# The first norm's conditioning summed on TensorE, lot by lot, between the products of the rows

## The chip, the cores and the metric

The kernel runs on one core of one Trainium2 chip. The metric is the device time of one execution in microseconds (us). TensorE (PE) multiplies, VectorE (DVE) and ScalarE (ACT) work elementwise, GpSimd (POOL) issues some transfers, SyncE (SP) issues most of them.

## The reference, cut to what matters

```python
def reference(x, c, ada_w, ada_b, ...):
    cond = silu(c)                                # (1, 1024)
    for l in range(2):
        mod = cond @ ada_w[l] + ada_b[l]          # 9 vectors of 1024 for each layer
        sh1, sc1, g1, sh2, sc2, g2, sh3, sc3, g3 = split(mod, 9)
        h = rmsnorm(x, ffn1_norm_g[l]) * (1 + sc1) + sh1
        x = x + 0.5 * g1 * swiglu(h, ffn1_w_in[l], ffn1_w_out[l])
        h = rmsnorm(x, mix_norm_g[l]) * (1 + sc2) + sh2
        x = x + g2 * token_mixing(h, ...)         # band attention, gated DeltaNet, sliding window
        h = rmsnorm(x, ffn2_norm_g[l]) * (1 + sc3) + sh3
        x = x + 0.5 * g3 * swiglu(h, ffn2_w_in[l], ffn2_w_out[l])
    return rmsnorm(x, final_norm_g)
```

There are 512 tokens of 1024 channels, and all is float32. The change bears on the first norm of layer 0 alone, and on `sh1` and `sc1` (2048 sums of 1024 products each), which it needs.

## The kernel before, in words

Channels lie on the 128 partitions, in KD = 8 tiles ("rows" here) of 512 tokens: `x[:, k, :]` is row k, 256 KB. A "unit" is 128 output columns of a weight matrix. Its weights (`raw`, 512 KB) come by a transfer on SP's queue into one of four buffers; ScalarE copies them, rounded, into `wh` (`split`, L918) and VectorE subtracts to get the rest `wl` (L1223). The activations are split in the same way into `uh` and `ul`. A unit is then 8 rows of three products of 128x512 in one PSUM bank: `wh` by `uh`, `wl` by `uh`, `wh` by `ul` (`unit`, L418). `wh` and `wl` have two buffers, so the split of unit n + 2 waits until unit n is multiplied.

Every engine has its own instruction stream, written out in order; semaphores tie them together, and an engine that waits holds all that stands behind the wait. Transfers are issued in order too.

The start: SP issues the conditioning vector, broadcast to all partitions (`cond`, 512 KB), two lots of `ada_w` (a lot is two reads of 512 KB: the weights of 128 outputs of shift, and of scale, transposed), then `x` (2 MB), the constants, and the other six lots; then it goes on to `raw`. ScalarE applies silu to `cond` and squares the rows of x (L927), GpSimd adds the squares (L380). TensorE sums over partitions with one-column products (`norm`, L452 and L456), ScalarE takes the root (L937), VectorE the reciprocal (L1239), and TensorE spreads it over the partitions (L461). Meanwhile VectorE computes the 16 groups of 128 sums: each is one SCALAR_TENSOR_TENSOR with an accumulator over 128x1024 (L1678, `ada`). In `norm` VectorE adds the bias (`mod`, L1245), makes `scale_eff` (L1247), splits units 0 and 1, and writes `t_buf` = x * scale_eff * root (L1260), row by row; ScalarE adds the shift and rounds (`uh`, L946), VectorE subtracts (`ul`, L1266).

The first two units of a norm are multiplied row by row, as rows become ready. `first_pair` (L438) has KD + LAG = 11 steps: step s does row s of unit 0 and row s - 3 of unit 1, in program order, waiting for `uh` and, ahead of the third product, for `ul`. From unit 2 on, all units go through `unit` (L418). Later conditioning sums go on in the same way on VectorE beside the products, from `ada_raw`, whose transfers GpSimd issues.

## Time and profile before

| | |
|---|---|
| median of 3 runs | 2467.81 us (2467.02 to 2468.46) |
| the profiled execution | 2468.16 us |
| its span, first to last instruction | 2466.5 us |
| busy: PE, DVE, ACT, POOL | 2376.0, 1267.9, 871.3, 93.3 us |
| moved by DMA | 319.27 MB |
| SP's first twelve issues (`cond`, two lots, `x`, constants) | 0.89 to 6.97 us |

Times in the trace are us from the span's start. A "busy" PE includes the pipelined ends of products, so two of them overlap in the records: the distance from start to start tells the pace, not the duration. Idle time of an engine is put down to what ended it (`<-`). A float32 product is recorded as two MATMUL records; a product of split operands as one.

### The profile page before, as it was taken

What the parts mean: (1) busy time and instruction counts of PE and PEld (TensorE: products, weight loads), DVE (VectorE), ACT (ScalarE), POOL (GpSimd) and SP (SyncE); (2) the same over time, 40 slices, a digit from 0 to 9 for tenths busy, and PEclk for the clock granted to TensorE, in tenths of its full rate; (3) what the DMA queues carried; (4) which work ended last, traced back from release to release, by engine and by line L of the source; (5) the groups of instructions that cost most, each with busy time, mean ns of one, the idle gap of its engine ahead of it and who ended that gap; (6) DMA issues with size and microseconds to landing.
All of it is one profiled execution on the core that took longest, in us unless ns stands there. A gap on an engine that the chain in (4) does not pass through costs nothing.

```text
span 2466.5 us, 35088 instructions
## 1 busy us (share of the span) xinstructions
PE 2376.0 (96%) x13428; PEld 1920.0 (78%) x13428; DVE 1267.9 (51%) x1659; ACT 871.3 (35%) x1232; POOL 93.3 (4%) x165
## 2 busy tenths in 40 slices
PE   4999999999999999999999999999999999999998
PEld 3888887777667878888878888877776777888887
DVE  6554556554365654433355545565445565543333
ACT  3431233332355444222344222344224553432222
POOL 2110010000000000000000000000000000000000
PEclk9999999999999999999999999999999999999999
DMA  7564563222223434432235646522222242343231
GB/s 288 195 212 147 186 210 99 86 71 88 79 69 123 155 102 145 162 102 96 100 111 196 209 140 198 194 77 73 78 87 70 102 162 98 124 159 125 85 107 64
DMA packets 93063, 319.27 MB, mean 129 GB/s; under 512 B 11856, under 2 KB 12240, under 8 KB 92832
## 3 DMA queue, kind: packets, MB, share of 16 engines
q1 hardware_dynamic: 57888, 215.87, 26.0%
q0 software_dynamic: 21248, 76.79, 9.6%
q10 hardware_dynamic: 13824, 25.17, 2.9%
q8 instruction: 73, 1.20, 0.2%
q14 instruction: 30, 0.25, 0.0%
HBM read 303.11 MB, written 14.68 MB: 129 GB/s over the span
## 4 chain that ended last, share of the span: by engine, by line
PE 91%; DVE 4%; ACT 3%; issue 1%; DMA 1%; SPq 0%; ACTq 0%; DVEq 0%
PE PS L418 76%; PE PS L865 3%; PE PS L438 3%; PE PS L634 3%; DVE ada L1678 1%; ACT sco L1110 1%; DVE wl L1223 0%; DMA ada<-in_ada_w_dram 0%; PE PS L535 0%; PE PS L797 0%; PE PS L642 0%; PE PS L809 0%; PE PS L841 0%; ACT wh L918 0%; PE PS L754 0%
## 5 line engine op out<-in xcount | busy, mean ns | idle before, releaser
L1223 DVE TENSOR_TENSOR wl<-raw,wh 128x1024 fp32r<-128x1024 f32 (+2 forms) x360 | 466.1, 1295 | 790.7 <-ACT wh L918 790.5
L418 PE MATMUL PS<-uh,wh 128*128 128x512 f32 x2144 | 855.7, 399 | 3.9 <-DVE ul L1643 2.2
L418 PE MATMUL PS<-uh,wl 128*128 128x512 f32 x2144 | 836.5, 390 | 0.0
L418 PE MATMUL PS<-ul,wh 128*128 128x512 f32 x2144 | 835.9, 390 | 0.0
L918 ACT ACTIVATE wh<-raw 128x1024 fp32r<-128x1024 f32 (+2 forms) x360 | 401.4, 1116 | 901.1 <-PE PS L418 883.2
L418 PEld LDWEIGHTS PS<-uh,wh 128*128 128x128 f32 x2144 | 403.1, 188 | 103.6 <-issue 12.3
L418 PEld LDWEIGHTS PS<-uh,wl 128*128 128x128 f32 x2144 | 403.0, 188 | 85.1
L418 PEld LDWEIGHTS PS<-ul,wh 128*128 128x128 f32 x2144 | 403.5, 188 | 83.9 <-issue 4.3
L418 PE MATMUL PS<-hh,wh 128*128 128x512 f32 x704 | 273.9, 389 | 0.0
L418 PE MATMUL PS<-hl,wh 128*128 128x512 f32 x704 | 273.9, 389 | 0.0
L418 PE MATMUL PS<-hh,wl 128*128 128x512 f32 x704 | 273.9, 389 | 0.0
L1274 DVE SCALAR_TENSOR_TENSOR ada_raw<-ada_raw,cond 128x1024 f32<-128x1024 f32 x144 | 172.2, 1218 | 0.1
L394 POOL DMA_DIRECT2D ada_raw<-in_ada_w_dram x144 | 76.3, 530 | 2149.8 <-DVE ada_raw L1274 2138.5
L418 PEld LDWEIGHTS PS<-hh,wh 128*128 128x128 f32 x704 | 132.2, 188 | 27.5
L418 PEld LDWEIGHTS PS<-hh,wl 128*128 128x128 f32 x704 | 132.2, 188 | 27.4
L418 PEld LDWEIGHTS PS<-hl,wh 128*128 128x128 f32 x704 | 132.2, 188 | 27.3
L963 ACT ACTIVATE hh<-h 128x512 f32 (+1 forms) x88 | 55.6, 632 | 177.7 <-DVE h L1310 177.7
L1314 DVE TENSOR_TENSOR hl<-h,hh 128x512 f32 (+1 forms) x88 | 60.9, 692 | 78.9 <-ACT hh L963 78.9
L1296 DVE SCALAR_TENSOR_TENSOR x<-PS,gate_eff,x 128x512 f32<-128x512 f32 x80 | 59.6, 746 | 19.9 <-PE PS L418 19.9
L1067 ACT ACTIVATE Ym<-PS 128x512 f32<-128x512 f32 x20 | 12.0, 598 | 155.0 <-PE PS L634 155.0
L927 ACT ACTIVATE sq<-x 128x512 f32<-128x512 f32 x49 | 30.8, 630 | 101.0 <-DVE x L1296 94.6
L1310 DVE TENSOR_TENSOR h<-silu_s,PS 128x512 f32<-128x512 f32 x88 | 59.8, 680 | 0.0
(230 smaller groups left out, 1829.8 us busy)
## 6 DMA issues: line engine op xcount, KB each, us to landing
raw<-in_ffn_in_dram SPq DMA_DIRECT2D x176, 512.0 KB, 3.5
ada_raw<-in_ada_w_dram POOLq DMA_DIRECT2D x144, 512.0 KB, 3.8
raw<-in_mix_in_dram SPq DMA_DIRECT2D x88, 512.0 KB, 3.5
raw<-in_ffn_out_dram SPq DMA_DIRECT2D x32, 768.0 KB, 4.5
raw<-in_ffn_out_dram SPq DMA_DIRECT2D x32, 640.0 KB, 3.8
g_in<-gates_dram ACTq DMA_DIRECT2D x48, 256.0 KB, 3.1
ada<-in_ada_w_dram SPq DMA_DIRECT2D x16, 512.0 KB, 11.0
raw<-in_mix_up_dram SPq DMA_DIRECT2D x16, 512.0 KB, 4.2
```

Source lines behind the costliest of these rows:

```text
L394: e.dma_start(ada_raw[:, j, :], a["ada_w"][u]).then_inc(ada_in[j].sem, 16)
L418: mm = e.matmul(PS[:, bank, :], w[:, j % 2, k * P:(k + 1) * P], v[:, k, :], start=(k == 0 and w is wh and v is xh), stop=(k == K - 1 and w ...
L438: mm = e.matmul(PS[:, banks[j], :], w[:, j, k * P:(k + 1) * P], v[:, k, :], start=(k == 0 and w is wh and v is uh), stop=(k == KD - 1 and ...
L634: mm = e.matmul(PS[r, bank, ts * CHUNK:(ts + 1) * CHUNK], lhs[r, ts, :], ident_c[r, :] if rhs is None else rhs[r, ts, :], start=True, stop ...
L865: mm = e.matmul(PS[:, 3 * (d % 2) + b, :], w[:, d % 2, k * P:(k + 1) * P], v[:, k, :], start=(k == ks[0] and w is wh and v is oh), stop=(k ...
L918: e.activation(wh[:, j % 2, 0:K * P], raw[:, j, 0:K * P], ACT.Copy).then_inc(hi_ready.sem, 1)
L963: e.activation(dst, h32[:, j // 2, :], ACT.Copy).then_inc(hh_done.sem, 1)
L1223: TTo(wl[:, j % 2, 0:K * P], raw[:, j, 0:K * P], wh[:, j % 2, 0:K * P], ALU.subtract)\
L1274: STT(out=ada_raw[:, j, :], in0=ada_raw[:, j, :], scalar=1.0, in1=cond[:, :], op0=ALU.mult, op1=ALU.mult, accum_out=ada_sum[:, bass.ds(u, ...
L1296: STT(out=x[:, d, :], in0=PS[:, bank, :], scalar=gate_eff[:, d:d + 1], in1=x[:, d, :], op0=ALU.mult, op1=ALU.add).then_inc(x_done.sem, 1)
L1310: TTo(h32[:, j // 2, :], silu_s[:, j // 2, :], PS[:, 2 + j // 2, :], ALU.mult)\
L1314: TTo(hl[:, slot, :].rearrange("p a n -> p (a n)"), h32[:, j // 2, :], hh[:, slot, :].rearrange("p a n -> p (a n)"), ALU.subtract).then_in ...
```

## The change

TensorE computes the first norm's sums. The weights are laid out anew on the host (`ada_first`: a lot is one read of 1 MB), the conditioning is also read as a column per row (`cond_k`, 128x8), and a lot k is 16 products: for each of the 8 rows of the contraction and for each half h of the lot's outputs, `cond_k`'s column, broadcast to 64 columns, against 128x128 of the weights. Each half goes to one half of the PSUM partitions, so every partition holds the sums of 64 shift outputs and of 64 scale outputs in its row. VectorE picks each partition's own sum out with the identity `ident_c` and an accumulator, two instructions of 128x64 a lot. TensorE does lot 0 between the norm's sums and the spread of the root, lot 1 after the spread, and lot s + 1 ahead of the products of step s of `first_pair`.

The normalised rows `xn` no longer hold the scale. ScalarE makes the shift and the scale of a row (one column each), then `uh` and, unrounded, `first_t`; VectorE subtracts. `x`, in four transfers, comes first on SP's queue, then the constants, and the lots are interleaved with the weights of units 0 to 3; the broadcast `cond`, which later sums need, comes last, and ScalarE's silu of it stands behind the last row. The adds of squares go from GpSimd to VectorE. TensorE starts with 20 products (`WAKE`) of the ones matrix, whose result nothing reads. GpSimd's table loads wait for unit 3's weights. All other norms stay as they were.

```diff
--- before.py
+++ after.py
@@ -40,6 +40,7 @@
 RAW = 4
 UNITS = 180
 LAG = 3
+WAKE = 20
 SUB = 60
 MIX = SUB
 M_C, M_A, M_IN = 8, 31, 44
...
@@ -144,12 +147,13 @@
         gate_hold = place("gate_hold", [P, SEQ], F32)
         ssq = place("ssq", [P, SEQ], F32)
         sq = place("sq", [P, 2, SEQ], F32)
+        first_t = [gate_hold[:, :], ssq[:, :], sq[:, 0, :], sq[:, 1, :]]
         h32 = place("h32", [P, 2, SEQ], F32, A0 + 57344)
         silu_s = place("silu_s", [P, 2, SEQ], F32, A0 + 61440)
         hh = place("hh", [P, KMAX, SEQ], F32R, A0)
         hl = place("hl", [P, KMAX, SEQ], F32R, A0 + KMAX * 2048)
         t_buf = place("t_buf", [P, 4, SEQ], F32, A0 + 49152)
-        ada0 = place("ada0", [P, 16, KD * P], F32, A0)
+        ada0 = place("ada0", [P, ADA_LOTS, KD, 2, P], F32, A0)
         oh = place("oh", [P, KD, SEQ], F32R, A0)
         ol = place("ol", [P, KD, SEQ], F32R, A0 + 16384)
         W0 = A0 + 32768
...
@@ -198,7 +204,12 @@
         cond_in = sig("cond_in")
         cond_done = sig("cond_done")
         layer_in = sig("layer_in", 16 * 5)
-        x_in = sig("x_in")
+        x_in = [sig(f"x_in{j}") for j in range(KD // 2)]
+        xn_done = sig("xn_done")
+        first_mods = sig("first_mods")
+        cond_k_in = sig("cond_k_in")
+        mean_in = sig("mean_in")
+        ada0_mm = sig("ada0_mm")
         ada0_in = [sig(f"ada0_in{j}") for j in range(ADA_LOTS)]
         ada_in = [sig(f"ada_in{j}") for j in range(2)]
         ada_step = sig("ada_step", ADA_LAYER, ADA_FIRST)
@@ -309,21 +320,18 @@
 
         @block.sync
         def _(e):
-            e.dma_start(cond[:, :], a["c"].broadcast_to([P, KD * P])).then_inc(cond_in.sem, 16)
-
-            def ada_lot(lot):
-
-                for v in (lot, KD + lot):
-                    e.dma_start(ada0[:, v, :], a["ada_w"][v]).then_inc(ada0_in[lot].sem, 16)
-            ada_lot(0)
-            ada_lot(1)
-            e.dma_start(x[:, :, :], a["x"]).then_inc(x_in.sem, 16)
-            for t, src in ((ident, "ident"), (ones_mean, "ones_mean"), (eps, "eps"), (final_g, "final_g"),
-                           (ada_b, "ada_b")):
+            e.dma_start(ones_mean[:, :], a["ones_mean"]).then_inc(mean_in.sem, 16)
+            for j in range(KD // 2):
+                e.dma_start(x[:, 2 * j:2 * j + 2, :], a["x"][:, 2 * j:2 * j + 2, :]).then_inc(x_in[j].sem, 16)
+            e.dma_start(cond_k[:, :], a["c_k"]).then_inc(cond_k_in.sem, 16)
+            e.dma_start(ident_c[:, :], a["ident_c"]).then_inc(consts_in.sem, 16)
+            for t, src in ((eps, "eps"), (ident, "ident"), (ada_b, "ada_b"), (final_g, "final_g")):
                 e.dma_start(t[:, :], a[src]).then_inc(consts_in.sem, 16)
             e.dma_start(norm_g[:, :, :], a["norm_g"]).then_inc(consts_in.sem, 16)
-            for lot in range(2, ADA_LOTS):
-                ada_lot(lot)
+
+            def ada_lot(lot):
+
+                e.dma_start(ada0[:, lot, :, :, :], a["ada_first"][lot]).then_inc(ada0_in[lot].sem, 16)
 
             def load(l, m, j, src, K):
 
@@ -336,7 +344,18 @@
                 def ffn(first, name):
                     m0 = first // RAW
                     for half, F in enumerate(F_HALF):
-                        with e.Fori(0, F // 2) as i:
+                        start = l == 0 and first == 0 and half == 0
+                        if start:
+
+                            for j in range(4):
+                                if j < 2:
+                                    ada_lot(j)
+                                elif j == 2:
+                                    for lot in range(2, ADA_LOTS):
+                                        ada_lot(lot)
+                                load(0, 0, j, a[name + "_in"][j], KD)
+                            e.dma_start(cond[:, :], a["c"].broadcast_to([P, KD * P])).then_inc(cond_in.sem, 16)
+                        with e.Fori(1 if start else 0, F // 2) as i:
                             for j in range(4):
                                 load(l, m0 + i, j, a[name + "_in"][l * 44 + F_HALF[0] * 2 * half + 4 * i + j], KD)
                         m0 += F // 2
@@ -373,17 +392,11 @@
         @block.gpsimd
         def _(e):
 
-            for d in range(1, KD - 1):
-                e.wait_ge(sq_done.sem, d + 1)
-                if d >= 2:
-                    e.wait_ge(ssq_done.sem, d - 1)
-                e.tensor_tensor(ssq[:, :], ssq[:, :], sq[:, d % 2, :], ALU.add).then_inc(ssq_done.sem, 1)
-
-            for lot in range(ADA_LOTS):
-                e.wait_ge(ada0_in[lot].sem, 32)
+
+            e.wait_ge(arrived[3].sem, 16)
 
             for t, src in ((tri, "tri"), (same_chunk, "same_chunk"), (tri_c, "tri_c"), (later_c, "later_c"),
-                           (ident_c, "ident_c"), (rot, "rot"), (cos, "cos"),
+                           (rot, "rot"), (cos, "cos"),
                            (sin, "sin"), (c_mask, "c_mask"), (a_mask, "a_mask")):
                 e.dma_start(t[:, :], a[src]).then_inc(tables_in.sem, 16)
             e.dma_start(level_mask[:, :, :], a["level_mask"]).then_inc(tables_in.sem, 16)
@@ -404,8 +417,6 @@
 
         @block.tensor
         def _(e):
-            e.wait_ge(consts_in.sem, 16 * 6)
-
             def unit(l, n, j, K, bank, xh, xl, waits=None, ks=None):
 
                 ks = range(K) if ks is None else ks
@@ -420,11 +431,25 @@
                 if ks[-1] == K - 1:
                     mm.then_inc(unit_done.sem, 1)
 
+            def first_sums(k):
+
+
+                e.wait_ge(ada0_in[k].sem, 16)
+                if k >= 2:
+                    e.wait_ge(ada_step.sem, 2 * (k - 1))
+                for kt in range(KD):
+                    for h in range(2):
+                        mm = e.matmul(PS[64 * h:64 * h + 64, 4 + k % 2, 0:P], cond_k[:, kt:kt + 1].broadcast_to([P, 64]),
+                                      ada0[:, k, kt, h, :], start=(kt == 0), stop=(kt == KD - 1))
+                mm.then_inc(ada0_mm.sem, 1)
+
             def first_pair(l, n, banks, s):
 
 
 
                 for step in range(KD + LAG):
+                    if (l, s) == (0, 0) and 1 <= step < KD - 1:
+                        first_sums(step + 1)
                     for j, k in ((0, step), (1, step - LAG)):
                         if not 0 <= k < KD:
                             continue
@@ -456,11 +481,16 @@
                     mm = e.matmul(PS[:, 6, t:t + 1], sq[:, 1, t * P:(t + 1) * P], ones_mean[:, 0:1],
                                   start=False, stop=t == TT - 1)
                 mm.then_inc(norm_mm.sem, 1)
+                if (l, s) == (0, 0):
+                    e.wait_ge(cond_done.sem, 1)
+                    first_sums(0)
                 e.wait_ge(rstd_done.sem, rstd_done.at(l, s + 1))
                 for t in range(TT):
                     mm = e.matmul(PS[:, 6, t * P:(t + 1) * P], rstd_tok[:, t:t + 1].broadcast_to([P, P]), ident[:, :],
                                   start=True, stop=True)
                 mm.then_inc(rstd_mm.sem, 1)
+                if (l, s) == (0, 0):
+                    first_sums(1)
 
             def ffn(l, s, first):
                 base_f = 22 * (s // 2)
...
@@ -875,6 +905,11 @@
                             e.wait_ge(ml_done.sem, ml_done.at(l, k + 1))
                         unit(l, n, j, KD, 6 + j % 2, uh, ul, m_there if j == 0 else None)
 
+
+            e.wait_ge(mean_in.sem, 16)
+            for _ in range(WAKE):
+                e.matmul(PS[:, 3, 0:P], ones_mean[:, :], ones_mean[:, :], start=True, stop=True)
+            e.wait_ge(consts_in.sem, 16 * 6)
             for l in range(DEPTH):
                 norm(l, 0)
                 ffn(l, 0, 0)
@@ -1196,15 +1231,44 @@
                     e.wait_ge(x_done.sem, x_done.at(l, out_index(l, 1, 0, d) + 1))
                     square(l, 1, d)
 
+            e.sem_inc(hi_ready.sem, RAW)
+            e.wait_ge(cond_k_in.sem, 16)
+            e.activation(cond_k[:, :], cond_k[:, :], ACT.Silu).then_inc(cond_done.sem, 1)
+            for d in range(KD):
+                e.wait_ge(x_in[d // 2].sem, 16)
+                square(0, -1, d)
+            e.wait_ge(consts_in.sem, 16 * 6)
+            e.activation(warm[:, 0:1], eps[:, 0:1], ACT.Sqrt)
+            root(0, 0)
+
+            def first_row(k):
+
+                e.wait_ge(ada_step.sem, 2 * k + 2)
+                e.activation(mod[:, k:k + 1], ada_sum[:, k:k + 1], ACT.Identity, bias=ada_b[:, k:k + 1])\
+                    .then_inc(first_mods.sem, 1)
+                e.wait_ge(mod_done.sem, 1)
+                e.activation(scale_eff[:, k:k + 1], ada_sum[:, KD + k:KD + k + 1], ACT.Identity,
+                             scale=norm_g[:, 0, k:k + 1], bias=scale_0[:, k:k + 1]).then_inc(first_mods.sem, 1)
+                e.wait_ge(first_mods.sem, 2 * k + 2)
+                e.wait_ge(xn_done.sem, k + 1)
+                if k >= 4:
+                    e.wait_ge(ul_done.sem, k - 3)
+                e.activation(uh[:, k, :], xn[k][:, :], ACT.Identity, scale=scale_eff[:, k:k + 1], bias=mod[:, k:k + 1])\
+                    .then_inc(uh_done.sem, 1)
+                e.activation(first_t[k % 4], xn[k][:, :], ACT.Identity, scale=scale_eff[:, k:k + 1],
+                             bias=mod[:, k:k + 1]).then_inc(t_done.sem, 1)
+
+            split(0, 0, 0, 0, KD)
+            first_row(0)
+            split(0, 0, 0, 1, KD)
+            for k in range(1, KD):
+                first_row(k)
+            e.sem_inc(mods_done.sem, 1)
             e.wait_ge(cond_in.sem, 16)
             e.activation(cond[:, :], cond[:, :], ACT.Silu).then_inc(cond_done.sem, 1)
-            e.sem_inc(hi_ready.sem, RAW)
-            e.wait_ge(x_in.sem, 16)
-            for d in range(KD):
-                square(0, -1, d)
-            e.wait_ge(consts_in.sem, 16 * 6)
             for l in range(DEPTH):
-                norm(l, 0, 0)
+                if l:
+                    norm(l, 0, 0)
                 ffn(l, 0, 0, False)
                 norm(l, 1, SUB)
                 mixing(l)
...
@@ -1671,15 +1735,50 @@
 
             for s in (lo_ready, unit_done, silu_done, h_done, x_done, in_done, mg_used):
                 e.sem_inc(s.sem, s.credit)
-            e.wait_ge(cond_done.sem, 1)
-            for lot in range(ADA_LOTS):
-                e.wait_ge(ada0_in[lot].sem, 32)
-                for v in (lot, KD + lot):
-                    STT(out=ada0[:, v, :], in0=ada0[:, v, :], scalar=1.0, in1=cond[:, :], op0=ALU.mult,
-                        op1=ALU.mult, accum_out=ada_sum[:, v:v + 1]).then_inc(ada_step.sem, 1)
+            for d in range(KD):
+                add_square(0, -1, d)
             e.wait_ge(consts_in.sem, 16 * 6)
+
+            STT(out=scale_0[:, :], in0=ada_b[:, KD:2 * KD], scalar=1.0, in1=norm_g[:, 0, :], op0=ALU.add, op1=ALU.mult)\
+                .then_inc(mod_done.sem, 1)
+            inverse_root(0, 0)
+
+            def first_sums(k):
+
+
+                e.wait_ge(ada0_mm.sem, k + 1)
+                for part in range(2):
+                    v = KD * part + k
+                    STT(out=ada0[:, k, 0, part, 0:CHUNK], in0=PS[:, 4 + k % 2, part * CHUNK:(part + 1) * CHUNK], scalar=1.0,
+                        in1=ident_c[:, :], op0=ALU.mult, op1=ALU.mult, accum_out=ada_sum[:, v:v + 1])\
+                        .then_inc(ada_step.sem, 1)
+
+            def normed(k):
+
+                TTo(xn[k][:, :], x[:, k, :], PS[:, 6, :], ALU.mult).then_inc(xn_done.sem, 1)
+
+            def first_lo(k):
+
+                e.wait_ge(uh_done.sem, k + 1)
+                e.wait_ge(t_done.sem, k + 1)
+                TTo(ul[:, k, :], first_t[k % 4], uh[:, k, :], ALU.subtract).then_inc(ul_done.sem, 1)
+
+            split(0, 0, 0, 0, KD)
+            e.wait_ge(rstd_mm.sem, 1)
+            first_sums(0)
+            normed(0)
+            split(0, 0, 0, 1, KD)
+            normed(1)
+            for k in range(1, KD):
+                first_sums(k)
+                first_lo(k - 1)
+                if k + 1 < KD:
+                    normed(k + 1)
+            first_lo(KD - 1)
+            e.wait_ge(cond_done.sem, 2)
             for l in range(DEPTH):
-                norm(l, 0, 0)
+                if l:
+                    norm(l, 0, 0)
                 ffn(l, 0, 0, False)
                 norm(l, 1, SUB)
                 mixing(l)
@@ -1715,6 +1814,10 @@
     o["x"] = _cols(i["x"].reshape(SEQ, D_MODEL)).transpose(0, 2, 1)
     o["c"] = i["c"].reshape(1, D_MODEL)
 
+
+    first = i["ada_w"][0, :, 0:2 * D_MODEL].reshape(KD, P, 2, KD, 2, CHUNK)
+    o["ada_first"] = np.ascontiguousarray(first.transpose(3, 1, 0, 4, 2, 5)).reshape(KD, P, KD, 2, P)
+    o["c_k"] = _cols(i["c"].reshape(D_MODEL))
     o["ada_w"] = np.ascontiguousarray(i["ada_w"].transpose(0, 2, 1)).reshape(-1, P, D_MODEL)
     o["ada_b"] = _cols(i["ada_b"].reshape(6 * 3 * D_MODEL))
     o["norm_g"] = _cols(np.stack([i["ffn1_norm_g"], i["mix_norm_g"], i["ffn2_norm_g"]], 1).reshape(6, D_MODEL))
```

In lines left out, buffers (`scale_0`, `cond_k`, `first_t`, `xn`) are placed and `ada0` takes the new layout. There too, waits for `tables_in` count 10 instead of 11, since `ident_c` moved to SP's queue, and `consts_in` counts the same six.

## Rows read from the trace of the kernel before

**Rows 1.** The page: the chain that ended last, by engine.

```profile
PE 91%; DVE 4%; ACT 3%; issue 1%; DMA 1%; SPq 0%; ACTq 0%; DVEq 0%
```

**Rows 2.** The chain that ended last, 0 to 130 us: start, us, what.

```profile
7.51 11.49 DMA ada<-in_ada_w_dram
...
19.02 18.35 DVE ada L1678 x24
...
41.93 13.38 PE PS L438 x48
55.31 74.85 PE PS L418 x330
```

**Rows 3.** Stretch 20 to 30: length, busy of each engine, PEclk, DMA share, GB/s.

```profile
20.00:30.00 10.00, 1.60 (x8) 1.63 (x8) 10.00 (x11) 2.01 (x4) 7.82 (x4) 1.00 1.02 408
```

**Rows 4.** Timeline of the start: start, us, engine, line, operation [idle before].

```profile
0.88 1.28 ACT L1200 ACT_TABLE_LOAD   x1 [0.88 <-PEq L1789]
...
15.55 0.63 ACT L927 ACTIVATE ssq<-x 128x512 f32<-128x512 f32 x1 [9.13 <-DMA x<-in_x_dram]
...
16.78 11.47 POOL L380 TENSOR_TENSOR ssq<-ssq,sq 128x512 f32<-128x512 f32 x6 [16.19 <-ACT sq L927]
...
28.40 1.84 PE L452 MATMUL PS<-ones_mean,ssq 128*128 128x1 f32 x8 [28.40 <-POOL ssq L380]
...
30.10 1.84 PE L456 MATMUL PS<-ones_mean,sq 128*128 128x1 f32 x8
...
33.49 1.99 ACT L918 ACTIVATE wh<-raw 128x1024 fp32r<-128x1024 f32 x2
...
38.11 2.08 PE L461 MATMUL PS<-ident,rstd_tok 128*128 128x128 f32 x8 [6.17 <-DVE rstd_tok L1239]
```

**Rows 5.** Groups of VectorE by line and shape: count, busy us, mean ns.

```profile
L1223 DVE TENSOR_TENSOR wl<-raw,wh 128x1024 fp32r<-128x1024 f32 x296 | 362.0, 1224 | 573.8 <-ACT wh L918 573.8
...
L1235 DVE TENSOR_TENSOR ssq<-ssq,sq 128x512 f32<-128x512 f32 x36 | 25.0, 694 | 25.1 <-ACT sq L927 25.1
...
L1643 DVE TENSOR_TENSOR ul<-up_m,uh 128x512 fp32r<-128x512 f32 x16 | 11.0, 685 | 0.2
...
L1528 DVE SCALAR_TENSOR_TENSOR st<-st,egl,PS 128x64 f32<-128x64 f32 x32 | 7.6, 278 | 23.4 <-PE PS L719 23.4
L1274 DVE DVE_READ_ACCUMULATOR ada_raw<-ada_raw,cond x92 | 7.6, 82 | 0.0
```

**Rows 6.** Timeline of TensorE about one run of L850.

```profile
757.04 0.40 PE L418 MATMUL PS<-uh,wl 128*128 128x512 f32 x1
757.36 1.09 PE L850 MATMUL PS<-pT,v_tok 128*64 128x128 f32 x16
758.39 0.50 PE L418 MATMUL PS<-uh,wh 128*128 128x512 f32 x1
758.73 0.40 PE L418 MATMUL PS<-ul,wh 128*128 128x512 f32 x1
```

**Rows 7.** Timeline of TensorE in the first pair of units.

```profile
42.92 0.63 PE L438 MATMUL PS<-ul,wh 128*128 128x512 f32 x1
43.35 0.63 PE L438 MATMUL PS<-uh,wh 128*128 128x512 f32 x1
...
45.91 0.44 PE L438 MATMUL PS<-uh,wh 128*128 128x512 f32 x1
```

**Rows 8.** Groups of ScalarE by line and shape.

```profile
L946 ACT ACTIVATE uh<-t_buf,mod 128x512 fp32r<-128x512 f32 x48 | 34.1, 721 | 39.6 <-DVE t_buf L1260 39.6
...
L1017 ACT ACTIVATE sc<-sc 128x16 f32<-128x16 f32 x2 | 0.4, 216 | 0.0
```

**Rows 9.** Stretches with waits of TensorE, columns as in rows 3.

```profile
410.20:412.00 1.80, 1.80 (x4) 1.42 (x5) 1.80 (x3) 0.94 (x2) 0.00 (x0) 0.50 0.69 262
684.00:688.00 4.00, 1.40 (x6) 0.60 (x6) 3.87 (x5) 2.71 (x5) 0.00 (x0) 0.96 0.00 0
784.00:788.00 4.00, 2.67 (x30) 2.19 (x27) 1.56 (x2) 3.60 (x6) 0.00 (x0) 1.00 0.30 89
```

7 lines of the change are left out of this document (5 added, 2 removed).

## The prediction

> **What bounds the kernel now.** I read the page first. TensorE is busy 2376.0 of 2466.5 us and carries 91% of the chain that ended last [rows 1]. The two layers are therefore priced by TensorE's own stream, and the change leaves that stream alone. What it can move is the start, so I read the chain of its first 130 us next [rows 2]. A DMA wait for lots of the conditioning weights leads to 24 entries of L1678 on VectorE (18.35 us), then come the split of weights, the norm, and at 41.93 the first product of the rows. The first pair of units takes 13.38 us, and at 55.31 unit 2 starts (L418). From there TensorE runs on with hardly a wait. **So one number decides: when unit 2 starts. It is 55.31 us now, and each us later is a us on the time.**
>
> Two views limit the start. The stretches say that the DMA engines are full (408 GB/s, share 1.02) [rows 3], and the timeline says what arrives when and how long the norm's pieces take [rows 4].
>
> **The first part: what arrives, and the norm.** x is read as landed at 15.55 [rows 4], behind 4.7 MB: the broadcast conditioning (0.5), four 512 KB reads of weights (2.1) and x (2.1). At 0.408 MB/us that is 11.6 us, so 3.9 us lie ahead of the stream. In the new order only 2.2 MB (the ones matrix and x, in four parts) have to be in: 3.9 + 5.3 = 9.2 us. The small conditioning (`cond_k`) is queued behind x, and ScalarE waits for it ahead of all squares: 9.6 us, with its activation 9.9. The squares are 0.63 us each [rows 4], and the adds move from GpSimd (six in 11.47 us [rows 4]) to VectorE at 0.69 us [rows 5]. Two squares and six adds with hand-overs of 0.1 us: the last add ends at 15.6. The norm's 16 matmul records follow. They took 28.40 to 31.94 before, 3.54 us with the clock down [rows 4]. The 20 `WAKE` products end near 10.4 by my estimate and TensorE idles for 5 us after them, so I take 3.54 again: 19.3 us. The table load for the root (1.28 us before [rows 4]) is hidden by the squares and these sums. Without that cover it would cost 1.3 us. Where the stall on the weights goes, what is late next is the chain from the root to the rows.
>
> **What TensorE has to sum.** One lot is 16 float32 products of 64 columns by 128, in two halves of the array in turn, and the trace has two records for each: 32. Before, L850 has this very form: 16 records start in 757.36 to 758.39, 64 ns each [rows 6]. A lot is 32 x 0.064 = 2.05 us. The change of tile shape costs as well. The record before starts 0.32 us ahead and the next one after takes 0.34, against 0.23 between two of the rows' products [rows 6], so 0.2 a lot: 2.25 us. That is at 2.4 GHz. With the clock at 1.2 GHz the rows' products start 0.43 us apart instead of 0.23 [rows 7]. In 410.2 to 412 such a stretch has the granted clock 0.50 [rows 9]; at the start the column says 1.00 throughout, so there I go by spacing. A cold lot is then an estimated 4.1 us.
>
> The nearest row says 64 ns a record. The Trainium skill ("TensorE: Matmul & The Clock Gate", "Back-to-back issue gap") gives some 81 ns as the sustained gap of a weight load and a product of 128 columns. By it a lot would be an estimated 2.6 us and the kernel some 3.5 us slower than my sum. The trace's own 64 ns decides.
>
> **The first row.** TensorE does lot 0 from 19.1, cold (4.1 us), to 23.3, though the reciprocal of the root is there by 20, and then the spread of the root (2.08 cold [rows 4], about 1 where the clock has risen): 24.3. VectorE then has two summing steps of 128x64. The nearest row in form is L1528 at 0.28 us, and 0.08 reads the sum [rows 5]; as they overlap, 0.48 for the two (0.36 to 0.7 as bounds, the upper from L1643). `normed(0)` takes 0.68: 25.5. ScalarE has two one-column steps inside that, then `uh` (0.72 [rows 8]) at 26.4 and the same again for `first_t` at 27.0.
>
> Here the written order costs: ScalarE splits unit 1 (1.0 us [rows 4]) only after `first_row(0)`, 28.0. VectorE has `split` of unit 1 ahead of `normed(1)`, `first_sums(1)` and `first_lo(0)`, so all three are queued behind that wait: 1.22 + 0.64 + 0.48 + 0.69 [rows 5], 31.0 us. Row 0's third product waits for this `ul`. Row 0 is done at 31.6; before, its third product started at 42.92 and the next at 43.35 [rows 7]. The start gives 11.7 us.
>
> **The steps after it.** In step s TensorE sums lot s+1, multiplies row s of unit 0, and from step 3 also row s-3 of unit 1. The sums are added work of 6 x 2.25 = 13.5 us that VectorE did before while TensorE was idle. There is a wait too: `first_lo(s)` stands on VectorE behind `first_sums(s+1)`, so behind the lot that TensorE has just summed. From the lot's end: 0.2 pipe, 0.1 hand-over, 0.45 steps, 0.69 `first_lo`, 0.13 to TensorE = 1.55 us, of which row s's first two products cover 0.45. Then 0.23 for the third product and 0.68 for unit 1's row. A step is 2.05 + 0.1 + 1.55 + 0.23 + 0.68 = 4.6 us, and 3.9 without unit 1's row. A lot of 1 MB lands every 2.6 us [rows 3], lot 7 at an estimated 33.3, so the DMA no longer binds and TensorE does. ScalarE needs about 1.9 us a step (two steps of 0.22, two of 0.72 [rows 8]) and VectorE 1.7; TensorE covers both.
>
> **The queues.** SP has twelve issues ahead of lot 0, as many as before lot 2 now (0.89 to 6.97 us); only x's four are large, and lot 0 lands near 12.6, well ahead of 19.1. Units 2 and 3 land at an estimated 35 and 36, the big conditioning at 37, long before their use near 61. GpSimd's table loads wait for unit 3's weights instead of the lots, and the 512 KB loads of later conditioning queue behind them, some 3 us later than before; VectorE first wants those beside unit 2's work, which is itself 9 us later. All this is priced at nothing; if it had no such cover it would be those 3 us.
>
> Before row 0's third product TensorE has idled nearly 4 us but for two products, and an idle time of 2.6 us (1.40 busy of 4 in 684 to 688) was enough to bring the clock down to 0.96 of that stretch [rows 9]. So step 1 starts cold: 5.7 instead of 3.9. Within the later steps TensorE is busy 3.4 of 4.6 us, 73%; a stretch with 2.67 of 4 held 1.00 [rows 9]. I take them as warm.
>
> Sum: 31.6 + 5.7 (step 1) + 3.9 (step 2) + 4 x 4.6 (3 to 6) + 2.1 (step 7) + 3 x 0.68 (8 to 10) = 63.7 us. At the seam ScalarE now runs the big conditioning's activation (table load 1.28 [rows 4], and about 1.0, as long as a split) ahead of the split for unit 2. It ends near 1 us after unit 0 is done; split and subtraction (1.0 + 1.22) then end some 0.8 us after unit 1 does. **Unit 2 starts at 64.5 against 55.31: +9.2 us.** The profiled execution took 2468.16 for a span of 2466.5, and the median of the runs is 2467.81. The same +9.2 on the median gives 2477.0 us. 0.2% (4.9 us) is about what a measurement of this kernel tells from no change, so this is slower, by 0.37%.
>
> **Bounds.** The norm's start may be 1 us off either way (how 32-byte rows land is in no row). The summing steps' bounds shift a step by -0.1 to +0.2, 1.2 us over six. The rise of the clock took 4.0 us from 41.93 here [rows 2, 7]; a sooner or later rise moves 1 us. With these the forecast's own range is +7 to +12.
>
> **Rivals.**
> - *The clock is up from lot 0 on.* Then lot 0 takes 2.05 instead of 4.1, the root's spread 0.3 less, step 1 loses its 1.8: unit 2 at 60.3, +5.0 us, 2472.8. For it: `WAKE` is there and the lots are dense. Against: 5 us without work ahead of the norm, and the norm's own records are 1-column ones that ran cold before [rows 4]. It decides if neither idle time brings the clock down. Chance 17%, half of it within 0.2%.
> - *The clock stays or falls back in the steps.* All six cold: steps of 6.1 and 7.4 us, unit 2 at 81, +26; half of them, about +13 to +17. For it: each step has a gap of 1.1 us. Against: 2.67 of 4 was enough [rows 9], and cold steps are 90% busy and should warm the clock. [...] Chance 13%.
> - *Not slower: a lot costs TensorE half.* If all records of the two halves overlapped fully with the next pair, at 32 ns, six lots save 6.2 and lot 0 about 2: unit 2 at 56.3, +1.0, 2468.8. It decides below about 1.4 us a lot. Against: the same form ran at 64 ns [rows 6]. Chance 10%, a third of it with enough luck elsewhere for a gain.
> - The forecast: 60%.
>
> Range with 8 in 10: from +4 (most of the warm case) to +16 (the light half of the cold one): 2471.5 to 2484. Faster 0.05 (the last rival's luck, and a mistake in the order), same 0.15, slower 0.80.
>
> **What the profile after would show.** Right: x landed near 9.5, the norm's sums ending near 19; lots of 32 records in about 2.05 us; `ul` of row 0 ready near 31; steps of 4.6 us, each with TensorE waiting for `ul` about 1.1 us; unit 2 at 62 to 67 with no weight DMA in the chain after 20 us. Wrong: a lot under 1.5 us or over 2.5; steps paced by DMA at 2.6 us; products 0.43 us apart inside steps 3 to 6; or any difference after unit 2 starts.

## The result, and the profile after

The changed kernel takes 2475.23 us (median of 8 runs, 2472.52 to 2477.39), the kernel before 2468.09 (8 runs, 2467.02 to 2470.08): +7.1 us, a ratio of 1.0028 with a 95% interval of 1.0019 to 1.0037. It is slower, where 2477.0 was forecast and 1.0037. The profiled execution has a span of 2475.4 us. One execution of the kernel before, of 4007.91 us with a mean granted clock of 0.56, is left out of all comparisons.

The chain that ended last, in order of time (start, us, what), answers to [rows 2]:

```profile
3.23 6.48 DMA cond_k<-in_c_k_dram
...
31.46 2.99 PE PS L442 x32
...
43.67 1.92 PE PS L442 x32
...
61.22 78.94 PE PS L429 x347
```

Unit 2 (L429 now) starts at 61.22 us instead of 55.31, so the start of the kernel accounts for 5.9 us. Between 31.46 and 52 the chain is TensorE's lots (L442), VectorE's subtraction, and the rows' products (L463); no transfer is in it after 9.71, when `cond_k` is there. VectorE's picks (L1752) stand in it between lot and subtraction. From 54.4 on it is ScalarE's: row 7's shift, scale and `first_t`, the table load and the silu of the broadcast conditioning, and the split for unit 2. Where TensorE doesn't wait, as at 55.31 before, the chain's entry is the end of the product ahead and the first record starts 0.16 us sooner; from record to record the start is 6.1 us later.

The timeline of the start (start, us, engine, line, operation) answers to [rows 4]:

```profile
2.78 6.40 PE L911 MATMUL PS<-ones_mean 128*128 128x128 f32 x40 [2.78 <-DMA ones_mean<-in_ones_mean_dram]
...
15.84 1.84 PE L477 MATMUL PS<-ones_mean,ssq 128*128 128x1 f32 x8 [6.66 <-DVE ssq L1299]
...
19.31 3.68 PE L442 MATMUL PS<-ada,cond_k 128*64 128x128 f32 x32
...
22.92 1.36 PE L489 MATMUL PS<-ident,rstd_tok 128*128 128x128 f32 x8
...
26.35 0.47 PE L463 MATMUL PS<-uh,wh 128*128 128x512 f32 x1 [0.17 <-ACT uh L1256]
...
26.82 1.04 ACT L953 ACTIVATE wh<-raw 128x1024 fp32r<-128x1024 f32 x1
27.89 1.23 DVE L1287 TENSOR_TENSOR wl<-raw,wh 128x1024 fp32r<-128x1024 f32 x1 [2.59 <-ACT wh L953]
...
29.92 0.69 DVE L1764 TENSOR_TENSOR ul<-gate_hold,uh 128x512 fp32r<-128x512 f32 x1
...
30.66 0.80 PE L463 MATMUL PS<-ul,wh 128*128 128x512 f32 x1 [3.61 <-DVE ul L1764]
...
31.39 3.04 PE L442 MATMUL PS<-ada,cond_k 128*64 128x128 f32 x32
```

The waking (L911) ends at 9.18, and TensorE then has nothing until 15.84. The norm's sums take 3.5 us as before, lot 0 takes 3.61. Row 0's first product is there at 26.35, but its third waits 3.61 us for `ul`: ScalarE's split of unit 1 starts at 26.82, VectorE's at 27.89, and the subtraction behind them at 29.92. One step later on (L442 is a lot, L463 the rows' products, L1764 the subtraction):

```profile
43.60 1.97 PE L442 MATMUL PS<-ada,cond_k 128*64 128x128 f32 x32
...
45.49 0.50 PE L463 MATMUL PS<-uh,wh 128*128 128x512 f32 x1
...
45.91 0.69 DVE L1764 TENSOR_TENSOR ul<-gate_hold,uh 128x512 fp32r<-128x512 f32 x1
...
46.65 0.50 PE L463 MATMUL PS<-ul,wh 128*128 128x512 f32 x1 [0.42 <-DVE ul L1764]
...
47.77 1.97 PE L442 MATMUL PS<-ada,cond_k 128*64 128x128 f32 x32
...
61.22 0.47 PE L429 MATMUL PS<-uh,wh 128*128 128x512 f32 x1 [0.64 <-DVE wl L1287]
```

From one lot to the next it is 4.17 us, of which the lot takes 1.89 to the next product's start; and the third product waits 0.42 us for the `ul` that VectorE writes after it has picked the new sums.

The granted clock (column after POOL's), in stretches of the changed kernel; columns as in [rows 3]:

```profile
9.00:13.00 4.00, 0.18 (x2) 0.00 (x0) 1.77 (x3) 2.79 (x6) 0.00 (x0) 1.00 1.06 403
13.00:15.00 2.00, 0.00 (x0) 0.00 (x0) 1.69 (x3) 1.50 (x4) 0.00 (x0) 0.53 1.01 422
15.00:23.00 8.00, 7.16 (x49) 6.84 (x49) 2.17 (x4) 3.31 (x5) 0.00 (x0) 0.50 1.02 422
...
30.00:34.00 4.00, 3.34 (x29) 2.90 (x31) 1.21 (x3) 2.09 (x4) 0.00 (x0) 0.57 0.99 406
38.00:56.00 18.00, 15.89 (x155) 11.26 (x156) 7.25 (x29) 9.97 (x20) 5.42 (x11) 1.00 0.26 79
```

The level is 2.4 GHz in 9 to 13 us although TensorE has stopped at 9.18 (the column says 1.00 from 0 on, but the waking's records start 0.21 us apart at first and 0.11 us at the end, so the level was 1.2 GHz when they began). Then it is 1.2 GHz until it has worked through lot 0, and again 1.2 GHz for most of 30 to 34, after the wait for row 0's `ul`. From 34 on it stays up, with TensorE 88% busy by its records.

What follows unit 2 was forecast as unchanged. It took 2475.4 - 61.22 = 2414.2 us in this execution, where the one before had 2466.5 - 55.31 = 2411.2. The last section comes back to these 3 us.

### The profile page after: what moved, and what is told of

Its sections match the earlier page's. It is cut to its first block, busy times and chain, and to the rows that moved or that the text cites. A ratio compares the mean times of both kernels' runs of the same rounds, so it can differ in the third digit from the quotient of the medians.

```text
span 2475.4 us, 35697 instructions
## 1 busy us (share of the span) xinstructions
PE 2403.9 (97%) x13724; PEld 1941.2 (78%) x13724; DVE 1251.1 (51%) x1664; ACT 870.8 (35%) x1249; POOL 81.6 (3%) x158
## 4 chain that ended last, share of the span: by engine, by line
PE 91%; DVE 4%; ACT 3%; issue 1%; DMA 0%; SPq 0%; DVEq 0%; ACTq 0%
PE PS L429 76%; PE PS L895 4%; PE PS L664 3%; PE PS L463 2%; PE PS L442 1%; ACT sco L1145 1%; PE PS L565 0%; PE PS L827 0%; PE PS L839 0%; PE PS L672 0%; ACT wh L953 0%; DVE wl L1287 0%; DVE t_buf L1324 0%; PE PS L489 0%; PE PS L871 0%
## 5 line engine op out<-in xcount | busy, mean ns | idle before, releaser
L429 PE MATMUL PS<-uh,wh 128*128 128x512 f32 x2144 | 855.3, 399 | 4.4 <-DVE ul L1707 2.0
L429 PE MATMUL PS<-uh,wl 128*128 128x512 f32 x2144 | 836.1, 390 | 0.0
L429 PE MATMUL PS<-ul,wh 128*128 128x512 f32 x2144 | 835.9, 390 | 0.0
L429 PEld LDWEIGHTS PS<-uh,wh 128*128 128x128 f32 x2144 | 403.0, 188 | 104.6 <-issue 13.4
L429 PEld LDWEIGHTS PS<-uh,wl 128*128 128x128 f32 x2144 | 402.8, 188 | 85.2
L429 PEld LDWEIGHTS PS<-ul,wh 128*128 128x128 f32 x2144 | 403.2, 188 | 83.8 <-issue 4.3
L429 PE MATMUL PS<-hh,wh 128*128 128x512 f32 x704 | 273.9, 389 | 0.0
L429 PE MATMUL PS<-hl,wh 128*128 128x512 f32 x704 | 273.9, 389 | 0.0
L429 PE MATMUL PS<-hh,wl 128*128 128x512 f32 x704 | 273.9, 389 | 0.0
L429 PEld LDWEIGHTS PS<-hh,wh 128*128 128x128 f32 x704 | 132.1, 188 | 27.5
L429 PEld LDWEIGHTS PS<-hl,wh 128*128 128x128 f32 x704 | 132.1, 188 | 27.5
L429 PEld LDWEIGHTS PS<-hh,wl 128*128 128x128 f32 x704 | 132.1, 188 | 27.4
```

The costliest lines, as they stand in the source:

```text
L429: mm = e.matmul(PS[:, bank, :], w[:, j % 2, k * P:(k + 1) * P], v[:, k, :], start=(k == 0 and w is wh and v is xh), stop=(k == K - 1 and w ...
```

## The experiments

Each profile gives the start of unit 2, which says what the start is worth, and the rest of the span. There are twelve experiments with eleven kernels (that of 10 is that of 3 again). The first eight ran once, so that of them the start of unit 2 is the measure, and the last four in five rounds against the kernel before. The starts are the chain's, as above. The ratios are those of the record and differ from the quotients of the medians by up to 0.0003.

| kernel | unit 2 starts | span | time, ratio to before |
|---|---|---|---|
| before | 55.31 | 2466.5 | |
| changed | 61.22 | 2475.4 | 1.0028 (1.0019 to 1.0037) |
| no waking | 60.98 | 2474.8 | one run |
| waking of 60 | 59.43 | 2471.5 | one run |
| splits first | 56.87 | 2465.5 | one run |
| subtraction first | 58.66 | 2475.8 | one run |
| short sums (incomplete sums) | 52.63 | 2463.7 | one run |
| all lots on VectorE | 57.59 | 2467.6 | one run |
| TensorE's order, all edits | 54.17 | 2467.4 | one run |
| mixed | 59.59 | 2476.3 | one run |
| mixed, second | 53.97 | 2463.7 | 1.0006 (0.9997 to 1.0015) |
| splits first, timed | 56.79 | 2465.5 | 1.0005 (0.9996 to 1.0015) |
| TensorE's order, tuned | 51.78 | 2465.7 | 0.9994 (0.9985 to 1.0003) |
| mixed, third | 47.81 | 2456.7 | 0.9971 (0.9961 to 0.9980) |

**1. Is the waking worth anything?**

```diff
-WAKE = 20
+WAKE = 0
```

> The changed kernel with WAKE = 0: the 20 products of the ones matrix are left out, nothing else. In the changed kernel they ran from 2.78 to 9.18 us, and the norm's sums at 15.84 ran at the cold pace all the same (1.70 us for 8 records to start). Theory A (the waking is lost before anything uses it): the norm's 16 records still take 3.5 us, lot 0 still about 3.6 us, unit 2 starts within 0.7 us of 61.22. Theory B (the waking brings the clock up sooner in lot 0): lot 0 and the spread of the root run cold to the end, 4.1 and 2.1 us, and unit 2 starts 1 us or more later, at 62.3 or beyond.

Unit 2 starts at 60.98. The lot that follows the norm takes what it took (19.02 to 22.63, 3.61 us), the spread 1.35. Theory A: the 20 products bring nothing. Unit 2 is 0.24 us sooner; the norm's sums begin 0.29 us sooner already (15.55), and one run doesn't say whether the waking costs that.

**2. Waking until the norm begins.**

```diff
-WAKE = 20
+WAKE = 60
```

> WAKE = 60 instead of 20, nothing else: 120 records, by the pace of the changed kernel (40 records in 6.4 us, the later ones 0.107 us apart) ending near 17.7, about 2 us after the last add of squares at 15.7. Theory A (the start is paced by a cold clock): the norm's sums, lot 0 and the spread run warm, 1.9 + 1.9 + 1.1 us instead of 3.5 + 3.6 + 1.3, which saves 3.5 us; the 2 us by which the products overrun come off it: the spread of the root starts near 21.5 instead of 22.92, unit 2 near 59.8. Theory B (ScalarE's root and the split bound that stage): the spread starts within 0.3 us of 22.92, and unit 2 stays at 61.2.

The timeline of TensorE:

```profile
8.82 9.32 PE L911 MATMUL PS<-ones_mean 128*128 128x128 f32 x82
17.98 0.95 PE L477 MATMUL PS<-ones_mean,ssq 128*128 128x1 f32 x8
...
19.75 1.97 PE L442 MATMUL PS<-ada,cond_k 128*64 128x128 f32 x32
21.65 1.16 PE L489 MATMUL PS<-ident,rstd_tok 128*128 128x128 f32 x8
...
29.19 0.50 PE L463 MATMUL PS<-ul,wh 128*128 128x512 f32 x1 [3.61 <-DVE ul L1764]
29.62 3.03 PE L442 MATMUL PS<-ada,cond_k 128*64 128x128 f32 x32
```

The norm's sums take 1.8 us to the lot's start instead of 3.5, the lot 1.90 instead of 3.61. The spread starts at 21.65 instead of 22.92 even though the waking held the norm's sums 2.3 us beyond the last add, and unit 2 at 59.43 (forecast 59.8). So that stage was paced by a clock at 1.2 GHz. The last row is what follows an idle time: after the 3.61 us wait for `ul` the lot takes 2.96 us to the next product's start (29.62 to 32.58).

**3. What holds row 0.**

```diff
             split(0, 0, 0, 0, KD)
-            first_row(0)
             split(0, 0, 0, 1, KD)
+            first_row(0)
...
             split(0, 0, 0, 0, KD)
+            split(0, 0, 0, 1, KD)
             e.wait_ge(rstd_mm.sem, 1)
             first_sums(0)
             normed(0)
-            split(0, 0, 0, 1, KD)
             normed(1)
```

> The splits of unit 1 go ahead of the first row on ScalarE and ahead of the wait for the spread root on VectorE; nothing else. In the changed kernel row 0's third product waited 3.61 us for ul (30.66). Theory A (the written order of the split is what holds row 0): ul of row 0 is ready near 27.6, its third product starts near 27.7, the clock may stay up through step 1 (1.1 us more): unit 2 starts at 57.1 to 58.3. Theory B (the wait is for first_t and the sums of lot 1, whatever stands between): the third product starts later than 29.5, and unit 2 moves by under 1.2 us.

```profile
26.25 0.47 PE L463 MATMUL PS<-uh,wh 128*128 128x512 f32 x1 [0.17 <-ACT uh L1256]
...
27.66 0.50 PE L463 MATMUL PS<-ul,wh 128*128 128x512 f32 x1 [0.71 <-DVE ul L1764]
28.09 1.97 PE L442 MATMUL PS<-ada,cond_k 128*64 128x128 f32 x32
```

Row 0's third product starts at 27.66 and waited 0.71 us instead of 3.61; the lot behind it is warm, 1.97 us in its records instead of 3.04. Unit 2 starts at 56.87, 4.35 us sooner, a little more than theory A gave. The order in which one split was written cost 2.9 us by itself and 1.1 to 1.4 us through the clock.

**4. The subtraction ahead of the pick.**

```diff
             for k in range(1, KD):
-                first_sums(k)
                 first_lo(k - 1)
+                first_sums(k)
```

> In VectorE's loop first_lo(k - 1) goes ahead of first_sums(k); nothing else. In the changed kernel the third product of rows 1 to 6 waited 0.42 us each, for a subtraction that stood behind the picking of the next lot's sums. Theory A (the order on VectorE makes that wait): the waits fall to about 0 in steps 3 to 6, to 0.5 at most in steps 1 and 2, steps 3 to 6 take 3.7 us instead of 4.18, unit 2 starts 1.7 to 2.5 us earlier, at 58.7 to 59.5. Theory B (uh of the next row is then late instead, since its sums are picked later): the wait moves to the first product of a row, and steps stay at 4.1 to 4.2 us.

```profile
42.41 1.97 PE L442 MATMUL PS<-ada,cond_k 128*64 128x128 f32 x32
...
44.87 0.40 PE L463 MATMUL PS<-ul,wh 128*128 128x512 f32 x1
...
45.89 1.97 PE L442 MATMUL PS<-ada,cond_k 128*64 128x128 f32 x32
```

From lot to lot it is 3.48 us instead of 4.17, and the third product of the row (44.87) follows the second without a wait. Unit 2 starts at 58.66: theory A. Of the 0.69 us a step, 0.42 is the wait in the records and the rest is the longer spacing on both sides of it. This execution's span is nonetheless 0.4 us longer than the changed kernel's: what followed unit 2 took 2417.1 us. The last section comes back to that, too.

**5. The price of TensorE's sums in the steps.**

```diff
-                for kt in range(KD):
+                for kt in range(KD if k < 2 else 1):
...
-                                      ada0[:, k, kt, h, :], start=(kt == 0), stop=(kt == KD - 1))
+                                      ada0[:, k, kt, h, :], start=(kt == 0), stop=(kt == (KD if k < 2 else 1) - 1))
```

> Lots 2 to 7 sum only the first of the eight rows of the contraction (2 float32 products a lot instead of 16), so seven eighths of those sums are left out of the computation; all waits, transfers and picks stay. It prices TensorE's sums in the steps. Theory A (TensorE paces the steps; a lot costs it 1.9 us): a step falls from 4.18 to about 2.7 us, bound by the chain pick, subtraction, third product, unit 1's row, and unit 2 starts 8 to 10 us earlier, at 51 to 53, which is before the old kernel's 55.31. Theory B (the arrival of the 1 MB lots, every 2.6 us, or ScalarE's 2.3 us a row were about to bind anyway, or the clock falls in the gaps): steps stay at 3.3 us or more and unit 2 moves by 5 us at most.

```profile
42.22 0.44 PE L442 MATMUL PS<-ada,cond_k 128*64 128x128 f32 x4
42.59 0.50 PE L463 MATMUL PS<-uh,wh 128*128 128x512 f32 x1
...
44.87 0.44 PE L442 MATMUL PS<-ada,cond_k 128*64 128x128 f32 x4
```

A lot is 4 records, 0.37 us to the next product, 1.52 less than the full one; the step is 2.65 us, 1.52 less. Unit 2 starts at 52.63, as theory A had it. So in these steps every us that TensorE sums is a us of the path. Unit 2 gains 8.6 us and not 6 x 1.52 = 9.1: row 0 comes 0.5 us sooner here for reasons outside the edit, and the first steps ran cold (0.50 granted in 30 to 38). The wait of 0.42 us for `ul` is in these steps as well.

**6. The new order without TensorE's sums.**

VectorE's part, shortened; SP's reads of `ada_w`, the `cond` ahead of lot 0 on SP and ScalarE, and the place of lot 0 ahead of the root are left out here.

```diff
             def first_sums(k):
-                e.wait_ge(ada0_mm.sem, k + 1)
+                e.wait_ge(ada0_in[k].sem, 32)
                 for part in range(2):
                     v = KD * part + k
-                    STT(out=ada0[:, k, 0, part, 0:CHUNK], in0=PS[:, 4 + k % 2, ...], scalar=1.0, in1=ident_c[:, :], ...)
+                    STT(out=ada0_t[:, 2 * k + part, :], in0=ada0_t[:, 2 * k + part, :], scalar=1.0, in1=cond[:, :], ...)
```

> The new order without TensorE's sums: all eight lots are summed on VectorE as before (two accumulating instructions of 128x1024 a lot, 1.15 us each to the next), in the place of the picks; the broadcast conditioning comes ahead of lot 0. It separates the two halves of the change. VectorE then needs 2.3 + 0.61 + 0.61 = 3.5 us a row. Theory A (the sums on TensorE cost more than they relieve): unit 2 starts at 56 to 59, 2 to 5 us before the changed kernel's 61.22. Theory B (TensorE's sums are the cheaper place, and the new order needs them): unit 2 starts at 61 or later.

Unit 2 starts at 57.59, 3.6 us sooner than with TensorE's sums, though 2.3 us later than in the old order. VectorE paces it. TensorE waits 5.12 us for row 0's `ul`, then 1.42 us in steps 1 to 3 and 0.56 in steps 4 to 6, and its granted clock is 0.50 from 15 to 40 and 0.52 in 40 to 56. The timeline:

```profile
40.50 0.79 PE L469 MATMUL PS<-ul,wh 128*128 128x512 f32 x1 [1.43 <-DVE ul L1778]
...
40.96 1.22 DVE L1749 SCALAR_TENSOR_TENSOR ada_t<-ada_t,cond 128x1024 f32<-128x1024 f32 x1
...
42.10 1.22 DVE L1749 SCALAR_TENSOR_TENSOR ada_t<-ada_t,cond 128x1024 f32<-128x1024 f32 x1
...
43.99 0.80 PE L469 MATMUL PS<-ul,wh 128*128 128x512 f32 x1 [0.56 <-DVE ul L1778]
```

The stretch from 40 to 56, columns as in [rows 3]:

```profile
40.00:56.00 16.00, 13.81 (x31) 9.44 (x32) 12.16 (x21) 11.14 (x19) 4.34 (x9) 0.52 0.44 138
```

The row's period is 43.99 - 40.50 = 3.49 us: two accumulating instructions and two of 128x512, as worked out, and VectorE goes from one to the next without a gap. This is theory A: in this order, with no other edit, the sums are dearer on TensorE than on VectorE. Not all of the 3.6 us is the sums' place: with the conditioning's silu moved ahead, TensorE goes into unit 2 without a wait, which is worth the 0.8 us of the seam; the cold clock takes some back (the ten products from 50.97 on start 0.43 us apart instead of 0.23, an estimated 2 us). Either engine alone starts unit 2 later in this order than the kernel before does, as long as the order itself is not mended (7 and 11).

The sums were dear on VectorE before, too: while GpSimd added squares (L380, 16.78 to 28.25), four of them took 2.20 us from start to start (20.46 to 29.27) instead of 1.15, and they are in the chain. Two of its instructions in the kernel before:

```profile
22.67 2.27 DVE L1678 SCALAR_TENSOR_TENSOR ada<-ada,cond 128x1024 f32<-128x1024 f32 x1
...
30.41 1.21 DVE L1678 SCALAR_TENSOR_TENSOR ada<-ada,cond 128x1024 f32<-128x1024 f32 x1
```

In 6, where VectorE itself adds, all take 1.15. The change removes this even without TensorE's sums; that GpSimd's adds were the cause was not tested by themselves.

**7. All edits, sums on TensorE.** The edits of 3 and 4, `WAKE = 60`, and

```diff
             for k in range(1, KD):
                 first_row(k)
+                if k == 4:
+                    e.wait_ge(cond_in.sem, 16)
+                    e.activation(cond[:, :], cond[:, :], ACT.Silu).then_inc(cond_done.sem, 1)
             e.sem_inc(mods_done.sem, 1)
-            e.wait_ge(cond_in.sem, 16)
-            e.activation(cond[:, :], cond[:, :], ACT.Silu).then_inc(cond_done.sem, 1)
```

> TensorE keeps all sums; the splits of unit 1 go first, the subtraction goes ahead of the pick, WAKE = 60, and ScalarE's work on the broadcast conditioning goes behind row 4 instead of ahead of the split for unit 2. If the single prices add (3.5 for the split, 2.2 for the subtraction, 1.4 for the waking, 0.6 for the seam), unit 2 starts near 53.5, 1.8 us before the old kernel's 55.31. If they hide each other, near 56 to 57.

Unit 2 starts at 54.17, 7.05 us sooner than in the changed kernel. The three edits gave 1.79, 4.35 and 2.56 us alone, 8.7 together, so they overlap by at least 1.65; the fourth, ScalarE's, never ran alone. Two places show in the profile. With the waking, row 0's third product comes 0.68 us sooner than in 3 (26.98 against 27.66), while without the splits first it came 1.47 us sooner (29.19 against 30.66): VectorE's split of unit 1, now ahead of the pick of lot 0, holds it until 23.6. And step 5, in which ScalarE has the conditioning, takes 4.14 us, step 4 3.49.

**8. Both engines.** The body of 6 for lots 0, 2, 4 and 6, that of the changed kernel for the others, and the edits of 2, 3 and 4.

> Lots 0, 2, 4 and 6 are summed on VectorE as in the old kernel, lots 1, 3, 5 and 7 on TensorE, with the splits first, the subtraction ahead of the sums and WAKE = 60; the broadcast conditioning comes ahead of lot 0. TensorE then has 1.9 us of sums in every second step, VectorE 2.3. Theory A (balance: TensorE 2.3, VectorE 2.5, ScalarE 2.3 us a row): unit 2 starts at 47 to 50, 5 to 8 us before the old kernel's. Theory B (the two engines wait for each other since each row needs its own lot in order): rows come at 3.3 us or more, and unit 2 starts at 53 or later.

Theory A missed: unit 2 starts at 59.59 and rows come every 4.2 us, as theory B had it (3.3 or more), each waiting for its own lot in turn. With the subtraction ahead of the sums, VectorE has nothing between its lot and the `first_t` that hangs on it:

```profile
34.73 0.69 DVE L1778 TENSOR_TENSOR ul<-sq,uh 128x512 fp32r<-128x512 f32 x1 [1.66 <-ACT sq L1266]
...
37.98 0.69 DVE L1778 TENSOR_TENSOR ul<-sq,uh 128x512 fp32r<-128x512 f32 x1 [1.66 <-ACT sq L1266]
```

It idles 1.66 us ahead of each subtraction, and a pair of rows takes 8.5 us (29.49 to 37.98). TensorE's clock is down in part as well: the lot at 40.73 takes 3.68 us in its records, with 0.50 granted in 40 to 44. What helped TensorE's lots in 4 hurts VectorE's own.

**9. The mixed kernel in a better order.** The kernel of 8 with `WAKE = 48`, and in VectorE's loop (against the changed kernel):

```diff
                 first_sums(k)
-                first_lo(k - 1)
+                if k in DV:
+                    first_lo(k - 1)
                 if k + 1 < KD:
                     normed(k + 1)
+                if k not in DV:
+                    first_lo(k - 1)
```

> As the mixed kernel (lots 0, 2, 4, 6 on VectorE), but the subtraction of the row before goes behind VectorE's own lot and the next normalised row, so that ScalarE makes the unrounded row meanwhile; and WAKE = 48, to end near 15.6. In the mixed kernel VectorE idled 1.66 us ahead of each subtraction. Theory A (that idle time was the loss): rows come every 2.65 us, unit 2 starts at 46 to 49, and the time is 5 to 9 us under the old kernel's (ratio 0.9965 to 0.998). Theory B (rows that need their own lot in turn leave one engine waiting whatever the order): unit 2 at 52 or later, no gain over the old kernel beyond 0.1%.

Unit 2 starts at 53.97, 1.34 us sooner than in the kernel before, and the time does not show it: 1.0006 (0.9997 to 1.0015), where 0.9995 would follow. Theory A's number failed again, and theory B's holds. The step from 59.59 to 53.97 is that of two edits, the order and the waking; from 7 to 11 the same trim of the waking gave 2.39 us. The idle time went to the other side:

```profile
32.01 0.23 DVE L1755 SCALAR_TENSOR_TENSOR ada<-PS,ident_c 128x64 f32<-128x64 f32 x1 [3.67 <-PE PS L448]
...
39.66 0.23 DVE L1755 SCALAR_TENSOR_TENSOR ada<-PS,ident_c 128x64 f32<-128x64 f32 x1 [2.58 <-PE PS L448]
```

VectorE now waits 2.6 to 3.7 us ahead of each pick, because TensorE has the lot behind the row before, whose `ul` comes only after VectorE's own lot.

**10. Splits first, timed.** The kernel of 3, in rounds.

> The kernel with the splits of unit 1 ahead of the first row, timed. In its one profile unit 2 started at 56.87, 1.6 us behind the old kernel's 55.31, while its time was 2.1 us under the old kernel's; what follows unit 2 took 2408.6 us there against 2411.2. Theory A (the time follows the start of unit 2, and the rest is scatter of the clock in the later norms): slower than the old kernel by 1.6 us, ratio 1.0002 to 1.0011. Theory B (something later gains with this order too): a ratio under 0.9998.

2470.09 us against 2468.22: +1.9 us, ratio 1.0005 (0.9996 to 1.0015), with unit 2 1.48 us late in the profile. The ratio is the one that theory A gave, but the interval holds 1 and just reaches theory B's 0.9998, so it leans to A and doesn't decide. It does say that the single run of 3, 2.1 us under its run of the kernel before, was no gain of that size: what followed unit 2 was short in it.

**11. All edits on TensorE, the waking trimmed.** The kernel of 7 with `WAKE = 48`.

> All lots on TensorE, splits first, subtraction ahead of the pick, ScalarE's work on the broadcast conditioning behind row 4, WAKE = 48 instead of 60. The kernel with 60 had unit 2 at 54.17 and its waking overran the norm's sums by 2.4 us. Expected: the norm's sums start near 15.8 and run warm, unit 2 starts at 51.5 to 52.5, 3 to 4 us before the old kernel, ratio about 0.9987. The rival: the clock falls in the gap between waking and sums and unit 2 stays at 54 or later.

Unit 2 starts at 51.78, within the forecast. The stretch that was at 0.50 in the changed kernel:

```profile
15.00:23.00 8.00, 7.32 (x93) 6.61 (x91) 4.68 (x11) 5.46 (x10) 0.00 (x0) 1.00 1.02 420
```

The trim alone, 60 to 48, is worth 2.39 us of the start (54.17 to 51.78). The time is 0.9994 (0.9985 to 1.0003), 1.0 us under the kernel before (2467.26 against 2468.22) and not clear of noise; 0.9987 was forecast, and the 3.5 us that unit 2 is sooner would be 0.9986, both just inside that interval.

**12. The mixed kernel with TensorE a step ahead.** The kernel of 9 with `WAKE = 46` and

```diff
-                if k >= 2:
-                    e.wait_ge(ada_step.sem, 2 * (k - 1))
+                if k >= 5:
+                    e.wait_ge(ada_step.sem, 2 * (k - 3))
...
-                    if (l, s) == (0, 0) and 1 <= step < KD - 1:
-                        first_sums(step + 1)
+                    if (l, s) == (0, 0) and 1 <= step < KD - 2:
+                        first_sums(step + 2)
```

The banks of the lots become `4 + k // 2 % 2`.

> As the second mixed kernel, but TensorE sums lots 3, 5 and 7 one step sooner, while VectorE sums the lot before; they take the two banks in turn so that the wait for the picks is four lots back, and WAKE = 46. In the second mixed kernel VectorE idled 2.6 to 3.7 us ahead of each pick, since TensorE only began that lot after the row before, and unit 2 started at 53.97. Theory A (that idle time was the loss): a pair of rows takes 5.3 us, unit 2 starts at 46 to 48.5, 7 to 9 us before the old kernel's 55.31, and the time is 4 to 9 us under the old one's (ratio 0.9965 to 0.9984). Theory B (ScalarE's 2.3 us a row with its hand-overs binds, or a cold clock in the gaps): unit 2 starts at 50 or later and the ratio stays over 0.9985.

```profile
31.91 1.22 DVE L1749 SCALAR_TENSOR_TENSOR ada_t<-ada_t,cond 128x1024 f32<-128x1024 f32 x1
...
36.55 0.69 DVE L1778 TENSOR_TENSOR ul<-gate_hold,uh 128x512 fp32r<-128x512 f32 x1 [0.18 <-ACT gate_hold L1266]
37.16 1.22 DVE L1749 SCALAR_TENSOR_TENSOR ada_t<-ada_t,cond 128x1024 f32<-128x1024 f32 x1
```

A pair of rows takes 37.16 - 31.91 = 5.25 us, and VectorE waits 0.18 us in it. Unit 2 starts at 47.81, and the time is 2461.26 us against 2469.09: -7.8 us, ratio 0.9971 (0.9961 to 0.9980). Theory A. It is faster than the kernel before, and the changed one stands at 1.0057 of it (1.0028 / 0.9971). So, with the order mended, half of the lots on TensorE (0.9971) beat all of them there (0.9994), since VectorE sums the others at the same time. Whether half beat none is not shown. All lots on VectorE were run only in the order of 6, not with the splits first and the waking; there VectorE's 3.49 us a row stood against 2.62 here.

## Why the prediction was right, point by point

The forecast was +9.2 us at the start of unit 2; the profile has +5.9, and the time +7.1. The direction, the mechanism and the place were right; the size of the start was not: 61.22 lies outside the 62 to 67 that the prediction gave as its sign of being right, +5.9 lies outside the forecast's own +7 to +12, and it is nearer to the 60.3 of the rival whose mechanism did not happen than to 64.5. The 3.3 us between 64.5 and 61.22 are the steps: 0.2 up to lot 2, 1.15 in step 1, 0.4 in step 2 and 1.8 in steps 3 to 6, less 0.25 in step 7. The prediction's two squares and six adds with their hand-overs sum to 15.9 by its own prices, where it wrote 15.6; the measured 15.70 doesn't tell them apart.

- **What arrives, and the norm.** Forecast: conditioning ready 9.9, last add 15.6, sums done 19.3. Measured: 9.74 plus its 0.21, 15.70, 19.39. The waking ended at 9.18 (10.4 was estimated); it helps nothing, as taken, and experiment 1 shows it.
- **Lot 0 and the first row.** Lot 0 took 3.61 us, 4.1 was forecast: twice the warm 1.89 is 3.78, so most of what was off is the warm price from which it came. The first product of row 0 came at 26.35 (forecast 26.4), the third at 30.66 (31.0 plus the hand-over). Experiment 3 shows that the order of the split was the cause.
- **A lot in the steps.** 2.05 us were taken from [rows 6], and 1.89 measured, 59 ns a record. The three sizes that the traces have, 4 records in 0.37 us (experiment 5), 16 in 1.03 [rows 6] and 32 in 1.89, lie on a line of 54 ns a record and 0.16 a lot. The 64 ns had that fixed part in it, spread over 16. The rival of half the price did not happen, yet the form is cheap: at the same granted 1.00 the waking's records, with weights of 128x128 instead of 128x64 and all on one tile, start 0.11 us apart (82 in 9.16 us in experiment 2), twice as far as the lot's. What of the two makes the difference was not tested. The 0.2 us around a lot for the tile shape are there as forecast (0.34 from 45.49 to the next product, 0.32 ahead of 43.60, against 0.23). The 81 ns of the Trainium skill ("TensorE: Matmul & The Clock Gate", "Back-to-back issue gap") would be 2.6 us and is not what this form does.
- **The wait for the subtraction.** Forecast 1.55 us from the lot's end to the third product, measured 45.49 to 46.65, 1.16: VectorE's two picks let the subtraction start after 0.30 us, where 0.45 was taken from L1528, and the pipe's end and the hand-over together were 0.12, not 0.3. TensorE's own wait in its records is 0.42 us, where about 1.1 was given as a sign. This is the term that was mis-sized most: a step (4.17) is 0.44 us under 4.61, four times, of which this is 0.39 and the lot 0.16, while the third product took 0.33 instead of 0.23 to the next. Experiments 4 and 5 show both terms on the path, 0.69 and 1.52 us a step.
- **Step 1** took 4.55 us instead of 5.7. It did start cold (0.57 granted in 30 to 34), but the clock rose within the lot: 2.97 us to the next product, between 1.89 and 3.78.
- **The seam.** Unit 2 starts 0.79 us after the next product would have (0.64 of it is the wait for `wl` in the records), 0.8 forecast. Step 7 took 2.35 us for 2.1.
- **After unit 2.** Nothing was forecast there, and the profiled execution took 3.0 us more; of the medians' 7.1 us, 1.2 are not in the 5.9 of the start. A difference after unit 2 was named as a sign of being wrong; whether this one is scatter stays open (below). The time is nearer to the forecast than the start is by luck: two errors offset each other in part, -3.3 us in the start, +1.2 after it.

Of the rivals, the clock that is up from lot 0 did not happen (0.50 granted in 15 to 23), nor did the clock fall in steps 3 to 6 (1.00 in 38 to 56), and a lot did not cost half. The clock fell once among the rows, after the 3.61 us wait ahead of step 1, and waits of 0.42 us did not bring it down. The Trainium skill ("TensorE: Matmul & The Clock Gate", "HAM oscillation — how this bites in real kernels") describes kernels in which a wait between bursts of products makes the next burst start cold; for that one wait the trace agrees (0.57 granted in 30 to 34). In experiment 6 the clock did stay down, though not by falling again and again: it was at 1.2 GHz before row 0 and did not rise before 55. The prediction had argued that cold steps are so busy that they would warm the clock. There TensorE was busy 13.8 of 16 us from 40 to 56 by its records, with waits of 0.56 us in steps 4 to 6, and stayed cold; in the changed kernel's step 1 (from 30.66) and in the kernel before (from 41.93) it rose after 3 and 4 us of work.

## What to carry to other kernels

Work moved onto the engine that sets the end pays only for what the others then finish sooner: here a lot cost 1.9 us of TensorE and freed 2.3 us of VectorE, but TensorE had the rows to do as well. With half of the lots on each, and the order mended, the kernel gained 7.8 us; with all on TensorE, and the order mended, it came out even (0.9994). When several engines pass rows along, write down for each step what stands ahead of the awaited instruction on its own queue; two reorderings of one line were worth 4.4 and 2.6 us, and the reordering of the subtraction that gained with all lots on TensorE stood in the way in the mixed kernel (8 and 9). Warming products were worth 1.8 us where they lasted until the real ones could begin and 2.3 us beyond, 2.4 more when that overrun was trimmed (7 and 11), and nothing where they ended 6.7 us ahead of them.

## What the runs showed of the hardware that I had not expected

The part after unit 2 is the same program in all kernels, and it took 2408.6 us (splits first) to 2417.1 (subtraction first) in the profiles. The granted clock goes with it. Two stretches of 100 us with a norm in them, columns as in [rows 3], first of the kernel with the splits first:

```profile
360.00:460.00 100.00, 96.60 (x426) 79.27 (x425) 62.28 (x83) 37.85 (x50) 2.11 (x4) 0.97 0.35 116
2060.00:2160.00 100.00, 96.67 (x426) 79.36 (x425) 50.47 (x66) 41.27 (x49) 2.64 (x5) 0.97 0.35 115
```

and of the one with the subtraction first:

```profile
360.00:460.00 100.00, 96.91 (x422) 79.74 (x421) 62.53 (x82) 37.15 (x49) 2.64 (x5) 0.95 0.36 117
2060.00:2160.00 100.00, 96.91 (x422) 79.73 (x421) 50.65 (x66) 42.65 (x50) 2.11 (x4) 0.95 0.33 107
```

0.97 stands against 0.95 both times. What is missing to 1.00, summed over the 24 such stretches from 60 to 2460, is 20 us of full clock in the first and 32 in the second; the times differ by 8.5. Over all 14 profiles this sum and what follows unit 2 go together (correlation 0.84, some 0.7 us a us; the column is rounded, so a sum may be off by 1 or 2 us). The waits of a norm bring the clock down to 1.2 GHz, and how long it stays there differs. At the norm near 410, by the granted clock in windows of 1 us, it stays for 6.8 us (from 407.8) in the kernel before and 6.8 (from 409.1) with the splits first, but for 10.2 (from 412.5) in the changed kernel and 10.3 (from 409.8) with the subtraction first, though this norm's program is the same in all four. Runs of one and the same kernel show such scatter: the second mixed kernel took 2465.53 us with a mean granted clock of 0.989 and 2475.06 with 0.984. So the time of one kernel scatters by up to 9.5 us, against effects of 1.5 to 8, and only medians of many runs tell them apart. For the changed kernel the same sum is 25 us and for the one before 23, so the clock accounts for part of the 3.0 us between these two profiles. Whether the 1.2 us of its median that the start does not explain are scatter, or come from where the norms now fall, stays open.
